# Output tiles 1 to 7 of each layer as three fp32r products of split operands, in a two-layer hybrid encoder

### Which function is being tuned?

```python
def merge_branches(branches, zg, p, l):
    gates = jax.nn.sigmoid(zg.astype(jnp.float32)).reshape(*zg.shape[:-1], N_BRANCH, D_MODEL)
    m = jnp.zeros(zg.shape[:-1] + (D_MODEL,), jnp.float32)
    for i, y in enumerate(branches):
        m = m + gates[..., i, :] * (y @ p['w_branch'][l, i]).astype(jnp.float32)
    return m.astype(zg.dtype) @ p['w_out'][l]

def prompt_layer(x, p, l):
    ...
    x = x + merge_branches((ya, yb, yc, yd), zg, p, l)
    x = x + channel_mix(x, p, l)     # RMS norm, then SwiGLU (layer 0) or top-2-of-8 experts (layer 1)
```

### Which lines change?

Output tile 0 stays in fp32. Tiles 1 to 7 of each layer go through `split_tile`, with the high parts of their weights in three rooms of `wo_hi`, and with `m` split into `mo_hi` (ScalarE, as each block is merged) and `mo_lo` (VectorE, behind the merges). ScalarE makes the high parts of tiles 1 and 2 ahead of the last attention output, that of tile 3 behind it, and those of tiles 4 to 7 after the squares of blocks 1 to 4; VectorE makes the low parts of tiles 1 and 2 ahead of the last merges and those of tiles 3 to 7 after additions 0 to 4. The high parts of dense tile 1 move from square 3 to square 5. The counts of semaphores elsewhere are adapted. Lines that only say ScalarE or VectorE mark whose program follows.

```diff
+OUT = SHEET_AT["out", 0]
+SPLITS = NSPLIT - RAW + KD - 1
...
+        with ExitStack() as out_phase_only:
+            _, wo_hi, _, mo_lo, mo_hi = (
+                out_phase_only.enter_context(nc.sbuf_tensor(name, [P, cols], F32R))
+                for name, cols in (("out_gap_1", KD * T), ("wo_hi", 3 * 1024), ("out_gap_2", 14 * T - 3 * 1024 + KD * T + 64),
+                                   ("mo_lo", KD * T), ("mo_hi", KD * T)))
...
+        def high_room(at):
+            return wi_hi[:, at % 4] if at < NSPLIT else wo_hi[:, (at - OUT - 1) % 3]
+        def split_number(l, at):
+            return SPLITS * l + (at - RAW if at < NSPLIT else NSPLIT - RAW + at - OUT - 1) + 1
...
             def split_tile(l, key, bank, signal):
                 at = SHEET_AT[key]
-                count = (NSPLIT - RAW) * l + at - RAW + 1
+                count = split_number(l, at)
+                src_hi, src_lo = (hn_hi, hn_lo) if at < NSPLIT else (mo_hi, mo_lo)
+                first = {RAW: 3 * KD * l, OUT + 1: 3 * KD * l + KD}.get(at)
                 out = ps[:, bank, 0:T]
-                hi = wi_hi[:, at % 4].rearrange("p (k c) -> p k c", k=KD)
+                hi = high_room(at).rearrange("p (k c) -> p k c", k=KD)
...
                 def high_low():
                     for k in range(KD):
-                        if at == RAW:
-                            pe.wait_ge(s["h_lo_made"], 2 * KD * l + k + 1)
-                        z = mm(out, hi[:, k, :], hn_lo[:, k], start=False, stop=(at == RAW and k == KD - 1))
+                        if first is not None:
+                            pe.wait_ge(s["h_lo_made"], first + k + 1)
+                        z = mm(out, hi[:, k, :], src_lo[:, k], start=False, stop=(at == RAW and k == KD - 1))
...
                 for k in range(KD):
-                    if at == RAW:
-                        pe.wait_ge(s["h_hi_made"], 2 * KD * l + k + 1)
-                    i = mm(out, hi[:, k, :], hn_hi[:, k], start=(k == 0), stop=False)
+                    if first is not None:
+                        pe.wait_ge(s["h_hi_made"], first + k + 1)
+                    i = mm(out, hi[:, k, :], src_hi[:, k], start=(k == 0), stop=False)
...
                 for d in range(KD):
                     if d >= 2:
                         pe.wait_ge(s["out_added"], KD * l + d - 1)
-                    col_tile(l, ("out", d), 2 + d % 2 if d < 2 else d % 2, "out_full", m, each="merged" if d == 0 else None)
+                    if d == 0:
+                        col_tile(l, ("out", d), 2, "out_full", m, each="merged")
+                    else:
+                        split_tile(l, ("out", d), 3 if d == 1 else d % 2, "out_full")
...
ScalarE
-            def norm(name, value, step):
+            def norm(name, value, step, l=None):
                 for k in range(KD):
                     act.wait_ge(s[name], value + step * k)
                     fn(h[:, k], x[:, k], ACT.Square).then_inc(s["sq_made"], 1)
+                    if l is not None and 1 <= k <= 4:
+                        sheet_high(l, OUT + 3 + k)
...
             def sheet_high(l, at):
                 act.wait_ge(*ring_full_at(44 * l + at // 3))
-                if at >= RAW + 4:
+                if at > OUT:
+                    if at > OUT + 3:
+                        act.wait_ge(s["out_full"], KD * l + at - 3 - OUT + 1)
+                elif at >= RAW + 4:
...
                     turn_out(kind, b)
                     sigmoid(l, br, tiles[-1])
+                    if (kind, b) == STEPS[-1][0:2]:
+                        sheet_high(l, OUT + 1)
+                        sheet_high(l, OUT + 2)
                     weighted_out(kind, b)
+                sheet_high(l, OUT + 3)
+                for k in range(KD):
+                    act.wait_ge(s["merged"], 32 * l + 24 + k + 1)
+                    fn(mo_hi[:, k], m[:, k], ACT.Copy).then_inc(s["h_hi_made"], 1)
...
             def norm_before_dense():
                 for k in range(KD):
                     act.wait_ge(s["out_added"], k + 1)
                     fn(h[:, k], x[:, k], ACT.Square).then_inc(s["sq_made"], 1)
-                    if k == 3:
+                    if 1 <= k <= 4:
+                        sheet_high(0, OUT + 3 + k)
+                    if k == 5:
                         landed(1)
                         high("gate", 1, 1)
                         high("up", 1, 1)
...
VectorE
             def sheet_low(l, *which):
                 for at in which:
-                    dve.wait_ge(s["wihi_made"], (NSPLIT - RAW) * l + at - RAW + 1)
+                    dve.wait_ge(s["wihi_made"], split_number(l, at))
...
-            def add_out(number):
+            def add_out(l):
                 for d in range(KD):
                     dve.wait_ge(s["out_full"], n("out_full"))
                     bank = 2 + d % 2 if d < 2 else d % 2
                     v.tensor_tensor(x[:, d], x[:, d], ps[:, bank, 0:T], ALU.add).then_inc(s["out_added"], 1)
                     if d >= 2:
-                        sum_square(number, d - 1)
+                        sum_square(2 * l + 1, d - 1)
+                    if d <= 4:
+                        sheet_low(l, OUT + 3 + d)
...
+                sheet_low(l, OUT + 1, OUT + 2)
                 merge(l, LAST, 0, 8)
-                add_out(2 * l + 1)
+                for k in range(KD):
+                    dve.wait_ge(s["h_hi_made"], 3 * KD * l + KD + k + 1)
+                    v.tensor_tensor(mo_lo[:, k], m[:, k], mo_hi[:, k].bitcast(F32), ALU.subtract).then_inc(s["h_lo_made"], 1)
+                add_out(l)
                 norm("norm_ffn", 5 + l, l > 0)
```

More of the change, by code:

```diff
@@ L236, in build @@
         xg = v3(abk_, KD, T)
-        hn_hi, hn_lo = v3(hn_hi, KD, T), v3(hn_lo, KD, T)
+        hn_hi, hn_lo, mo_hi, mo_lo = (v3(t, KD, T) for t in (hn_hi, hn_lo, mo_hi, mo_lo))
+        wo_hi = wo_hi[:, :].rearrange("p (r c) -> p r c", r=3)
         wi_hi = wi_hi[:, :].rearrange("p (r c) -> p r c", r=4)
         slot_r = ring_r[:, :].rearrange("p (r s c) -> p r s c", r=RING, s=3)
+        def high_room(at):
+            return wi_hi[:, at % 4] if at < NSPLIT else wo_hi[:, (at - OUT - 1) % 3]
+        def split_number(l, at):
+            return SPLITS * l + (at - RAW if at < NSPLIT else NSPLIT - RAW + at - OUT - 1) + 1
         logsum = za_[:, 0:2 * T].rearrange("p (j t) -> p j t", j=2)
@@ L581, in split_tile @@
                 for k in range(KD):
-                    i = mm(out, lo[:, k, :], hn_hi[:, k], start=False, stop=(at > RAW and k == KD - 1))
+                    i = mm(out, lo[:, k, :], src_hi[:, k], start=False, stop=(at > RAW and k == KD - 1))
                 if at == RAW:
@@ L979, in second_gu @@
                             if q == 0:
-                                pe.wait_ge(s["h_hi_made"], KD + k + 1)
+                                pe.wait_ge(s["h_hi_made"], 2 * KD + k + 1)
                             mm(outs[q], tile(w_hi, q, k), h_hi[:, k], start=(k == 0), stop=False)
@@ L986, in second_gu @@
                     for k in range(KD):
-                        pe.wait_ge(s["h_lo_made"], KD + k + 1)
+                        pe.wait_ge(s["h_lo_made"], 2 * KD + k + 1)
                         for q in range(2):
@@ L1334, in sheet_high @@
                         act.wait_ge(s["ga_full"], KD * l + old - 18 + 1)
-                fn(wi_hi[:, at % 4], slot[:, (44 * l + at // 3) % RING, at % 3], ACT.Copy).then_inc(s["wihi_made"], 1)
+                fn(high_room(at), slot[:, (44 * l + at // 3) % RING, at % 3], ACT.Copy).then_inc(s["wihi_made"], 1)
             def h_high(l):
@@ L1697, in _ @@
                 else:
-                    norm("out_added", KD * l + 1, 1)
+                    norm("out_added", KD * l + 1, 1, l)
                     experts()
@@ L1739, in norm @@
                     for k in range(KD):
-                        dve.wait_ge(s["h_hi_made"], 2 * KD * raw + k + 1)
+                        dve.wait_ge(s["h_hi_made"], 3 * KD * raw + k + 1)
                         v.tensor_tensor(hn_lo[:, k], h[:, k], hn_hi[:, k].bitcast(F32), ALU.subtract) \
@@ L1747, in sheet_low @@
                 for at in which:
-                    dve.wait_ge(s["wihi_made"], (NSPLIT - RAW) * l + at - RAW + 1)
+                    dve.wait_ge(s["wihi_made"], split_number(l, at))
                     place = (44 * l + at // 3) % RING
-                    v.tensor_tensor(slot_r[:, place, at % 3], slot[:, place, at % 3], wi_hi[:, at % 4].bitcast(F32),
+                    v.tensor_tensor(slot_r[:, place, at % 3], slot[:, place, at % 3], high_room(at).bitcast(F32),
                                     ALU.subtract).then_inc(s["wilo_made"], 1)
@@ L2085, in dense @@
                 for k in range(KD):
-                    dve.wait_ge(s["h_hi_made"], KD + k + 1)
+                    dve.wait_ge(s["h_hi_made"], 2 * KD + k + 1)
                     v.tensor_tensor(h_lo[:, k], h[:, k], h_hi[:, k].bitcast(F32), ALU.subtract).then_inc(s["h_lo_made"], 1)
```

### Where does the old version spend its time?

How to read it: one execution, slowest core, us unless ns; L and a number is a source line. 1 busy time by engine, 2 the same in 40 slices (tenths; PEclk the granted TensorE clock), 3 DMA queues, 4 the chain that set the end, 5 groups by cost and what they waited for, 6 DMA issues and landing times.

```text
span 1982.4 us, 28252 instructions
## 1 busy us (share of the span) xinstructions
PE 1957.7 (99%) x10741; PEld 1627.2 (82%) x10741; DVE 1486.7 (75%) x1849; ACT 1061.6 (54%) x1217; POOL 158.0 (8%) x133
## 2 busy tenths in 40 slices
PE   9999999999999999999899999999999999999998
PEld 8988677899989987776688888888888888888886
DVE  6853475588768832682888989889888898888987
ACT  5612341333336411441677677777676777777765
POOL 2010001455440100000000000000000000000000
PEclk9999999999999999999999999999999999999999
DMA  8341223244443622033599998999999999999995
GB/s 301 135 81 65 101 94 147 98 166 172 171 160 136 159 51 99 33 128 117 200 362 344 358 339 347 360 344 358 347 353 345 345 362 345 353 345 346 359 354 197
DMA packets 62472, 469.75 MB, mean 237 GB/s; under 512 B 7792, under 2 KB 8048, under 8 KB 10640
## 3 DMA queue, kind: packets, MB, share of 16 engines
q1 hardware_dynamic: 59040, 459.86, 61.8%
q0 software_dynamic: 3312, 8.25, 2.3%
HBM read 464.76 MB, written 3.33 MB: 236 GB/s over the span
## 4 chain that ended last, share of the span: by engine, by line
PE 92%; DVE 6%; ACT 1%; POOL 0%; issue 0%; DVEq 0%; ACTq 0%; POOLq 0%
PE ps L1131 10%; PE ps L1126 10%; PE ps L1128 10%; PE ps L722 8%; PE ps L1151 5%; PE ps L1157 5%; PE ps L1152 5%; PE ps L551 5%; PE ps L746 3%; PE ps L575 2%; PE ps L582 2%; PE ps L569 2%; PE ps L1001 2%; PE ps L1004 2%; PE ps L999 2%; PE ps L1139 1%
## 5 line engine op out<-in xcount | busy, mean ns | idle before, releaser
L2214 DVE TENSOR_TENSOR ring_r<-ring,unit_hi 128x2048 fp32r<-128x2048 f32 x288 | 652.9, 2290 | 107.0 <-ACT unit_hi L1599 104.7
L1599 ACT ACTIVATE unit_hi<-ring 128x2048 fp32r<-128x2048 f32 x288 | 542.9, 1914 | 0.0
L1126 PE MATMUL ps<-unit_hi,hg_hi 128*128 128x512 f32 x896 | 248.5, 399 | 0.6 <-issue 0.6
L1128 PE MATMUL ps<-unit_hi,hg_lo 128*128 128x512 f32 x896 | 241.1, 391 | 0.0
L722 PE MATMUL ps<-h,ring 128*128 128x288 f32 x768 | 212.8, 414 | 1.2 <-ACT log_decay L1454 1.2
L1131 PE MATMUL ps<-ring_r,hg_hi 128*128 128x512 f32 x772 | 211.7, 396 | 1.4 <-DVE ring_r L2214 1.4
L1128 PEld LDWEIGHTS ps<-unit_hi,hg_lo 128*128 128x128 f32 x896 | 168.3, 188 | 37.1
L1126 PEld LDWEIGHTS ps<-unit_hi,hg_hi 128*128 128x128 f32 x896 | 161.6, 188 | 31.2 <-ACT hg_hi L1592 0.8
L1151 PE MATMUL ps<-unit_hi,h_e_hi 128*128 128x512 f32 x448 | 178.4, 398 | 3.0 <-DVE h_e_lo L2230 3.0
L1152 PE MATMUL ps<-unit_hi,h_e_lo 128*128 128x512 f32 x448 | 176.2, 393 | 0.0
L1131 PEld LDWEIGHTS ps<-ring_r,hg_hi 128*128 128x128 f32 x772 | 144.9, 188 | 35.3 <-DVE ring_r L2214 1.9
(11 more groups left out here) (433 smaller groups left out, 3134.5 us busy)
## 6 DMA issues: line engine op xcount, KB each, us to landing
ring<-in_w_exp SPq DMA_DIRECT2D x288, 1024.0 KB, 4.9
ring<-in_w_mix SPq DMA_DIRECT2D x43, 1536.0 KB, 6.6
unit<-in_w_exp SPq DMA_DIRECT2D x48, 1024.0 KB, 4.8
ring<-in_w_ffn SPq DMA_DIRECT2D x22, 1536.0 KB, 6.6
rel_table<-rel_rows POOLq DMA_DIRECT2D x16, 256.0 KB, 9.7
const<-in_const SPq DMA_DIRECT2D x1, 1186.0 KB, 18.1
x<-in_xT SPq DMA_DIRECT2D x1, 1152.0 KB, 5.3
out_yT<-x SPq DMA_DIRECT2D x4, 288.0 KB, 2.2
```

Of the source, the lines that this page charges most:

```text
L1126: mm(out, hg_hi[:, hp, 4 * w + k, :], hi[:, 512 * k:512 * k + 512], start=(w == 0 and k == 0), stop=False)
L1128: mm(out, hg_lo[:, hp, 4 * w + k, :], hi[:, 512 * k:512 * k + 512], start=False, stop=False)
L1599: fn(unit_hi(q), unit(q), ACT.Copy).then_inc(s["uhi_made"], 1)
L2214: v.tensor_tensor(unit_lo(q), unit(q), unit_hi(q).bitcast(F32), ALU.subtract).then_inc(s["ulo_made"], 1)
```

### How fast was the old version?

| | |
|---|---|
| median of 3 runs | 1986.28 us (1981.63 to 1987.24) |
| the profiled execution's own time | 1984.33 us |
| its span in the profile | 1982.4 us |
| TensorE matmul busy | 1957.7 us (99%) |
| VectorE busy | 1486.7 us (75%) |
| ScalarE busy | 1061.6 us (54%) |
| GpSimd busy | 158.0 us (8%) |
| granted TensorE clock, mean | 0.997 of full |

### Did it help?

New time over old: 0.9944, so faster.

| | before | after |
|---|---|---|
| median | 1985.95 us (6 runs, 1981.39 to 1988.74) | 1973.61 us (6 runs, 1972.38 to 1975.04) |
| ratio | | 0.9944, 95% interval 0.993 to 0.9958 |
| profiled execution, own time | 1984.33 us | 1972.99 us |
| its span | 1982.4 us | 1971.3 us |

A forecast was written before the change was run, and what follows sets the result against it. TensorE was taken to bound the kernel at the output tiles: 1986.3 us before, minus 2.4 for 14 cheaper tiles, plus 0.4 for what is added at the end of attention and the split, gives 1984.3 us, range 1980.0 to 1988.0 us.

The forecast's parts named there:

- 3.73 us each: Output tiles 1 to 7: price of a 24-product fp32r tile, from 164.1 us of TensorE over 44 tiles already computed so.
- a tile gets cheaper by only 0.17 us: Output tiles 1 to 7 of both layers: fp32r instead of fp32 saves 0.17 us a tile, 2.4 us over 14.
- The 3.90 us of the fp32 tile: Layer 0's output tiles: eight keep TensorE busy 31.2 us without idle time, 3.90 us per tile of eight fp32 products.
- The seams: End of attention and split of the merged sum: added work nearly fits beside TensorE, 0 to 0.5 us a layer, 0.2 taken.
- strongest way to the other side: Both layers: low parts delay merges 2.4 us and hold tile 1 by 3.7 us, 1996 us; slower by over 0.3%: 0.07.
- VectorE needs some 2.2 us in a tile of 3.73: Output tiles: VectorE's low part, addition and sum of squares take some 2.2 us a tile, beside TensorE's path.

### Why was the prediction wrong?

The prediction was 1984.3 us, 2 us less than before; 1973.61 us were measured, 12.3 us less. That TensorE bounds the output tiles and that the gain is the difference of two prices was right. With the fp32 products put back and all the side work of ScalarE and VectorE kept, the kernel took 1983.35 us, against 1973.61 us with the change.

The step that failed is the price of the new tile: "3.73 us each" for a tile of 24 fp32r products, and with it "a tile gets cheaper by only 0.17 us". The new tile takes 3.19 us and gets cheaper by 0.70. The 3.73 came from adding the busy times of three groups over 44 tiles. A group's busy time runs from the first start to the last end of each of its blocks, and the records overlap: a block of eight is 1.23 us long, while the next block starts after 1.07 us. Three groups that take turns count this 0.16 us three times in each tile, which makes 3.67 of the 3.73 us; some first blocks of 1.33 or 1.43 us make the rest. The 3.90 us of the fp32 tile came from one group that ran through without a turn, so there nothing was counted twice, and the two numbers could not be subtracted. The timeline of the kernel before has the right price in the very tiles of the input projection that the 3.73 was taken from:

```profile
33.10 1.22 PE L575 MATMUL ps<-hn_hi,wi_hi 128*128 128x288 f32 x8
34.16 1.23 PE L569 MATMUL ps<-hn_lo,wi_hi 128*128 128x288 f32 x8
...
36.29 1.22 PE L575 MATMUL ps<-hn_hi,wi_hi 128*128 128x288 f32 x8
```

From 33.10 to 36.29 is 3.19 us for 24 products, and in the dense layer of the same profile 24 such products take 3.20 us (395.51 to 398.71). In the changed kernel the tiles start every 3.19 us. The difference to 3.90 is 0.70 us a tile, and 14 tiles make 9.8 us; the two output stages (31.18 to 26.36 us in layer 0, 37.25 to 32.38 us in layer 1) of the profiles give 9.69 us. That is the main cause of the measured outcome: three fp32r products of 0.133 us each replace one fp32 product of 0.487 us (31.18 us over 64), and no other stage differs by it. With the tiles split in layer 1 alone, its output stage had all of its 4.87 us and that of layer 0 none, and the kernel took 1979.99 us.

The page "FP8 and Floating Point Precision" of the Trainium skill (section "TensorE Precision Notes") says that true FP32 takes four passes through the array. If a product in fp32r is one pass, three for four would be a ratio of 0.75, an estimate from that page; the trace has 3.19 over 3.90, 0.82, since one fp32 product is only 3.66 times one fp32r product here, and the measurement decides. The page "Perfetto Trace Analysis" of the Trainium skill (section "Tensor Engine Instruction (MATMUL, LD_WEIGHTS)") says that the start shown for TensorE is that of the read of the operands, ahead of the array's work, and the end an estimate. That agrees with records that are 0.29 us long and start 0.133 us apart.

The seams went as predicted or better. The two low parts and two high parts fit into the idle time at the end of attention: from the first product of the last merges to the first output tile it is 8.94 us before (322.00 to 330.94) and 8.93 us after. The prediction had allowed 0.2 us a layer. Its strongest way to the other side, merges late by 2.4 us and tile 1 by 3.7 us, did not occur. "VectorE needs some 2.2 us in a tile of 3.73" was true of VectorE's own work and not the limit of the side work: with one of the three products left out, the last tiles of layer 0 waited on a loop of 3.05 us, addition, square, high part and low part through two engines. In a row of tiles of 3.19 us each, the side work so has 0.14 us of room a tile, where VectorE's own 2.2 us would leave 1.

The rest of the 12.3 us between the medians is not the price of the products. Between the two profiles 1.37 us is one stretch at half clock in the dense layer of the kernel before. It was absent there, in one profile each, with only the dense high parts moved and with all fp32 products back, so fp32 output tiles do not bring it by themselves. Beyond the span, a run takes 1.7 us in the mean after the change and 2.0 us before, also 2.0 us with the dense high parts moved alone, and 1.6 us with the fp32 products back and the side work kept: 0.3 us that go with the kernels that have the side work, why is open. Open is too whether the changed kernel has such stretches less often: the mean clock of its six runs is 0.9973, that of 24 runs of the kernel before 0.9968. At equal clock, 0.998, two runs after and four before differ by 1983.07 - 1972.68 = 10.4 us, and the products' 9.7 us and the 0.3 us make 10.0 of them.

The range of 1980.0 to 1988.0 us failed by the same step; with 3.20 us a tile the sum would have been 1986.3 - 9.8 + 0.4 = 1976.9 us, 3.3 us above the measured median.

### What carries over to other kernels?

Price a block of TensorE work by the distance between starts in the timeline, in a stretch where the engine never waits, and never by the busy time of a group that takes turns with others; before two prices are subtracted, see that both were read in the same way. Products in three fp32r parts pay on 288 columns (0.40 us against 0.49 us) as long as the parts are made beside TensorE. Bound the side work by the longest loop through the engines, not by the work of each engine (3.05 us against 2.2 us here).

### What did the runs show of the hardware?

Single stretches at half clock, at places that differ between executions of nearly the same program. The profile before has three (382, 785 and 957 to 963 us), that of the changed kernel two (890 to 895 and 945 to 955 us), that of the fp32 products put back two (210 and 955 to 965 us). The places are few and come back: 210 to 215 us is low in three of the six profiles, and 785 us in the kernel before is the same place in layer 1's mixers (the same lines of TensorE stand around it, and in both the stretch has 22 records and a clock of 0.66); 890 to 900 us is low in three, and some part of 945 to 965 us in five. A stretch of 5 us that holds one whole shows a granted clock of 0.66, that is 1.7 us of half clock lost, and the stage that holds it is 1.4 to 1.8 us longer: layer 1's mixers took 326.4 us with one and 324.8 us without, and the first output tile started at 332.4 us with one at 210 us and at 330.6 us without. At 785 us and 210 us TensorE was fully busy in the stretch and in the 10 us ahead of it; at 382 us it had idled 1.89 us, a microsecond before the clock fell, and in the profiles of four other kernels it idled there 1.87 to 1.91 us and kept the clock. The runs' spread follows: in the 24 runs of the kernel before, the mean time is 1981.5 us at a mean clock of 0.999, 1983.1 us at 0.998 and 1988.7 us at 0.995. What makes the clock fall under a busy TensorE no run here shows.
